# Key tiles rotated by one on even cores instead of swapped in pairs, in a decoder layer on eight cores

### Which function is being tuned?

```python
# fox: full causal, s += c_q - c_k with c = cumsum(log_sigmoid(f_logit + b_f))
# window: kpos <= qpos and qpos - kpos < 512, s += bias[bucket(qpos - kpos)]
# selected: 16 blocks of 64 keys by importance, same bias; bucket 31 from distance 128 on
def compress_blocks(kv, pe, w1, w2):          # 255 blocks of 32 keys, stride 16
    blk = kv[:, idx] + pe[:, None, :]
    return jax.nn.silu(blk @ w1) @ w2
# compressed: softmax(q kc * SCALE + bias[bucket(qpos - cmp_end)]), and its sums rank the blocks
```

### Which lines change?

Keys are now rotated: odd cores keep token order, even cores have all tiles moved up by one place (the last one stands first). The core's own tile is then always the second of its pair, at place 2g + 1. Place 0 on even cores holds a tile that lies ahead of all queries there; it is shut out by -BIG in the forget sums, by a factor 0 in the window and by a memset of -1 in the selected branch. The compression input stays in rotated order: the shift by 8 blocks is made in the second layer, with weights multiplied by the 0/1 vector. Window tiles start at 2g - 3 instead of 2g - 4, only one fox tile is masked, selected tiles are multiplied by a bias from 2g instead of 2g - 1 on.

```diff
-def swap_tiles(a, par):
-    if par == 0:
-        return a
-    v = a.reshape(*a.shape[:-1], -1, 2, 128)
-    return v[..., ::-1, :].reshape(a.shape)
+def turn_tiles(a, par):
+    return a if par else np.roll(a, 128, axis=-1)
...
-            elif ph == "win" or j >= 2 * g - 1:
+            elif ph == "win" or j >= 2 * g:
                 later(3, ("pm", g, ph, j))
...
-    return list(range(2 * g + 2)), [j for j in range(2 * g - 4, 2 * g + 2) if j >= 0], list(range(2 * g + 2))
+    return list(range(2 * g + 2)), [j for j in range(2 * g - 3, 2 * g + 2) if j >= 0], list(range(2 * g + 2))
...
-                    edge = j >= 2 * g
+                    edge = j == 2 * g + 1
```

The bias tables at the start (TensorE), and how the compressed branch's table now goes through DRAM (SyncE); the broadcast moves from after group 1 to after group 3:

```diff
-        for n in range(3):
-            i_ = mm(e, bank(n + 1)[0:8, 0:512], tblf[0:33, :], ohw[0:33, n * 512:(n + 1) * 512], True, True)
...
-        for k in range(25):
-            i_ = mm(e, bank(0)[:, k * 8:(k + 1) * 8], ohc[0:33, k * 128:(k + 1) * 128], tbld[0:33, :], True, True)
+        mm(e, bank(1)[0:8, 0:512], tblf[0:33, :], ohw[0:33, 0:512], True, True)
+        mm(e, bank(2)[0:8, 0:256], tblf[0:33, :], ohw[0:33, 512:768], True, True).then_inc(*t_w.up("w"))
+        mm(e, bank(3)[0:8, 0:384], tbld[0:33, :], ohs[0:33, :], True, True).then_inc(*t_w.up("s"))
+        mm(e, bank(4)[0:8, 0:512], tbld[0:33, :], ohc[0:33, :], True, True).then_inc(*t_w.up("c"))
...
+            if j == 8:
+                e.wait_ge(*st_row.at("c"))
+                for qh in range(8):
+                    src = bass.AP(rows_c, 7 - qh, [[32, 16], [512, 8], [1, 25]])
+                    e.dma_start(out=BAx[16 * qh:16 * qh + 16, :, :], in_=src).then_inc(*ld_ba.up(qh, 16))
...
-            if stl == 1:
-                e.wait_ge(*st_row.at("s"))
+            if stl == 3:
+                e.wait_ge(*st_row.at("c"))
...
-                            in_=rows_dram[:, 0:1536].rearrange("h (o n) -> h o n", o=1).broadcast_to([8, 128, 1536])).then_inc(*st_bc.up("w", 16))
+                            in_=rows_w.rearrange("h (o n) -> h o n", o=1).broadcast_to([8, 128, 768])).then_inc(*st_bc.up("w", 16))
```

SyncE also issues the first two x tiles ahead of the tables instead of behind them. The compression tiles in the projection stage, on ScalarE and VectorE:

```diff
-                    e.activation(sv[:, :, 1, :], ov[:, :, 0, :], AF.Copy, scale=c01[:, 1:2])
-                    e.activation(sv[:, :, 0, :], ov[:, :, 1, :], AF.Copy, scale=c01[:, 1:2]).then_inc(*a_swp.up((stl, n)))
+                if n == 5:
+                    e.activation(VCTb[:, :, stl * 32:(stl + 1) * 32], o.rearrange("p (b l) -> p l b", l=16), AF.Copy).then_inc(*a_fmA.up((stl, n)))
...
-                    dst = (KCTb if n == 4 else VCTb)[:, :, stl * 32:(stl + 1) * 32].rearrange("p l b -> p b l")
-                    v.scalar_tensor_tensor(dst, o.rearrange("p (b l) -> p b l", l=16), c01[:, 0:1], swp.rearrange("p (b l) -> p b l", l=16),
-                                           ALU.mult, ALU.add).then_inc(*a_fmD.up((stl, n)))
+                if n == 4:
+                    v.tensor_copy(KCTb[:, :, stl * 32:(stl + 1) * 32], o.rearrange("p (b l) -> p l b", l=16)).then_inc(*a_fmD.up((stl, n)))
```

At the end of the projection stage, on VectorE, the position inputs of the compression are converted ahead of the last copies, and the forget sums (now five doubling steps instead of a chain of 16) come behind them; on TensorE the second layer has twice the matmuls:

```diff
-                if stl == 7 and n == 8:
-                    forget_sums(v)
...
+        v.wait_ge(*c_pe.at(0))
+        v.tensor_copy(peW[:, 0, :], bank(2)[:, 0:2]).then_inc(*c_peW.up(0))
+        forget_sums(v)
...
-            for hc in range(2):
-                i_ = mm(e, bank(0)[:, 0:255], W2K2[:, hc, :], a1T[:, g, hc, 0:255], hc == 0, hc == 1)
+            for w in range(2):
+                c0 = 8 - 8 * w
+                for hc in range(2):
+                    i_ = mm(e, bank(0)[:, 0:255], W2Kp[:, w, hc, :], a1T[:, g, hc, c0:c0 + 255], (w, hc) == (0, 0), (w, hc) == (1, 1))
```

More of the change, by code:

```diff
@@ L78, in make_consts @@
     ind[np.arange(4096) // 64, np.arange(4096)] = BIG
[L79 to L83, removed]
+    c["ind"] = turn_tiles(ind, par)
+    dw = np.arange(768) - 127
     c["ohw"] = _onehot_or_off(dw, (dw >= 0) & (dw < 512))
-    ds = np.concatenate([a * 128 + m for a in away_s])
+    ds = np.arange(384) - 127
     c["ohs"] = _onehot_or_off(ds, ds >= 0)
-    q = np.arange(128)
-    dc = np.concatenate([par * 128 + q - 16 * (k - 10) - 31 for k in range(25)])
+    r, m = np.divmod(np.arange(512), 32)
+    dc = 16 * (31 - m) + r - 384 + 129 + 128 * par
     c["ohc"] = _onehot_or_off(dc, dc >= 0)
@@ L332, in _program @@
     identb = A0.get([128], BF16)
-    mb = [A0.get([128], BF16) for _ in range(2)]
+    mb0 = A0.get([128], BF16)
     gat = A0.get([8], F32)
@@ L354, in _program @@
     R0 = A0.cur
[L357 to L360, removed]
+    AT_ = Alloc(tables_lo, kf_end)
+    ohc = AT_.get([512], F32)
+    ohw = AT_.get([768], F32)
+    ohs = AT_.get([384], F32)
     tblf = AT_.get([8], F32)
@@ L402, in _program @@
     bfrep = AC2.get([8], F32)
-    duo = AC2.get([16, 8], F32)
+    pre = [xns[0].bitcast(F32)[:, i * 256:i * 256 + 256].rearrange("p (j h) -> p j h", h=8) for i in range(2)]
     AO = Alloc(R0, ebw_lo)
@@ L575, in sp @@
     def sp(e):
-        e.dma_start(out=gat, in_=D["gat"][:, :]).then_inc(*ld_gain.up("gat", 16))
-        e.dma_start(out=gml, in_=D["gml"][:, :]).then_inc(*ld_gain.up("gml", 16))
-        e.dma_start(out=c01, in_=D["c01"][:, :]).then_inc(*ld_gain.up("c01", 16))
+        for j in range(2):
+            e.dma_start(out=xts[j], in_=xf_v[j]).then_inc(*ld_x[j].up(j, 16))
         e.dma_start(out=tblf[0:32, :], in_=D["tbl"][:, :]).then_inc(*ld_t.up("tbl", 16))
@@ L584, in sp @@
         e.dma_start(out=ohc[0:33, :], in_=D["ohc"][:, :]).then_inc(*ld_t.up("ohc", 16))
-        for j in range(2):
-            e.dma_start(out=xts[j], in_=xf_v[j]).then_inc(*ld_x[j].up(j, 16))
-        for j in range(2, 5):
+        e.dma_start(out=gat, in_=D["gat"][:, :]).then_inc(*ld_gain.up("gat", 16))
+        e.dma_start(out=gml, in_=D["gml"][:, :]).then_inc(*ld_gain.up("gml", 16))
+        e.dma_start(out=c01, in_=D["c01"][:, :]).then_inc(*ld_gain.up("c01", 16))
+        for j in range(2, 6):
             e.wait_ge(*a_xn.at(j - 2))
             e.dma_start(out=xts[j % 2], in_=xf_v[j]).then_inc(*ld_x[j % 2].up(j, 16))
[L590 to L594, removed]
+        e.wait_ge(*t_x.at("s"))
+        e.dma_start(out=rows_w, in_=roww[0:8, :]).then_inc(*st_row.up("w", 16))
+        e.dma_start(out=rows_s, in_=rows_[0:8, :]).then_inc(*st_row.up("s", 16))
+        e.wait_ge(*t_row.at())
+        e.dma_start(out=rows_c.ap(), in_=rowc[0:8, :]).then_inc(*st_row.up("c", 16))
+        for j in range(6, 32):
             e.wait_ge(*a_xn.at(j - 2))
             e.dma_start(out=xts[j % 2], in_=xf_v[j]).then_inc(*ld_x[j % 2].up(j, 16))
+            if j == 8:
[3 more added lines that the diff above has]
+                    e.dma_start(out=BAx[16 * qh:16 * qh + 16, :, :], in_=src).then_inc(*ld_ba.up(qh, 16))
         e.wait_ge(*a_xn.at(31))
@@ L612, in sp @@
         e.wait_ge(*st_bc.at("s"))
-        for k in range(3):
-            src = bass.AP(ebs_s, k * 256 + 127, [[767, 128], [128 * 768, 8], [1, 128]])
+        for k in range(5):
+            src = bass.AP(ebs_w, (4 - k) * 128 + 127, [[767, 128], [128 * 768, 8], [1, 128]])
+            e.dma_start(out=EBW[:, k, :, :], in_=src).then_inc(*ld_eb.up(("w", k), 16))
+        for k in range(2):
+            src = bass.AP(ebs_s, (1 - k) * 128 + 127, [[383, 128], [128 * 384, 8], [1, 128]])
             e.dma_start(out=EBS[:, k, :, :], in_=src).then_inc(*ld_eb.up(("s", k), 16))
-        for k in range(6):
-            src = bass.AP(ebs_w, k * 256 + 127, [[1535, 128], [128 * 1536, 8], [1, 128]])
-            e.dma_start(out=EBW[:, k, :, :], in_=src).then_inc(*ld_eb.up(("w", k), 16))
         e.wait_ge(*st_q.at(7))
@@ L818, in act @@
         norm_act(e, 1)
-        for n in range(3):
[L821 to L826, removed]
+        e.wait_ge(*t_w.at("w"))
+        e.activation(roww[0:8, 0:512], bank(1)[0:8, 0:512], AF.Exp)
+        e.activation(roww[0:8, 512:768], bank(2)[0:8, 0:256], AF.Exp).then_inc(*t_x.up("w"))
+        e.wait_ge(*t_w.at("s"))
+        e.activation(rows_[0:8, :], bank(3)[0:8, 0:384], AF.Exp).then_inc(*t_x.up("s"))
         norm_act(e, 2)
@@ L842, in act @@
             tsl = slice(stl * 512, (stl + 1) * 512)
-            for n in (1, 3, 4, 5, 7, 9, 11, 13, 15):
+            for n in range(1, 16, 2):
                 o = bank(2 + n % 4)
                 e.wait_ge(*a_fm.at((stl, n)))
[L846 to L853, removed]
-                    e.activation(sv[:, :, 1, :], ov[:, :, 0, :], AF.Copy, scale=c01[:, 1:2])
-                    e.activation(sv[:, :, 0, :], ov[:, :, 1, :], AF.Copy, scale=c01[:, 1:2]).then_inc(*a_swp.up((stl, n)))
+                if n == 5:
+                    e.activation(VCTb[:, :, stl * 32:(stl + 1) * 32], o.rearrange("p (b l) -> p l b", l=16), AF.Copy).then_inc(*a_fmA.up((stl, n)))
                 elif n < 8:
                     dst = {1: KF[:, 1, tsl], 3: KF[:, 3, tsl], 7: KW[:, tsl]}[n]
-                    if n == 1 and stl == 0:
-                        e.wait_ge(*st_row.at("s"))
                     e.activation(dst, o, AF.Copy).then_inc(*a_fmA.up((stl, n)))
@@ L864, in act @@
```

(51 more changed lines are left out.)

143 lines of the change are left out of this document (76 added, 67 removed).

### Where does the old version spend its time?

The page is one execution under the profiler, slowest core; times in us unless marked ns, Lnnn a source line. Parts: engine busy times, 40 slices in busy tenths (PEclk is TensorE's granted clock), DMA queues, the critical chain, the costliest instruction groups (busy, mean ns, idle before and its releaser), DMA issues.

```text
span 1822.0 us, 40825 instructions; the slowest of 8 cores (1816.1 to 1822.0 us)
## 1 busy us (share of the span) xinstructions
PE 1599.5 (88%) x14652; PEld 901.4 (49%) x14652; DVE 834.4 (46%) x1654; ACT 973.3 (53%) x1542; POOL 194.4 (11%) x246
## 2 busy tenths in 40 slices
PE   5979999778788888787878788999999999899897
PEld 3545665645555555555545554444444444444343
DVE  1434544466676766757565652332340440540422
ACT  3435554178888989898979793332230330330311
POOL 3000002101111111101010101222100000000000
PEclk9989999869999999998989898999999999999898
DMA  9673334922323232323232368210365375374453
GB/s 175 139 173 91 94 105 76 145 33 50 50 50 56 44 67 37 61 37 61 37 61 37 55 165 236 70 47 0 99 190 175 104 205 154 123 196 121 134 151 108
DMA packets 150566, 182.63 MB, mean 100 GB/s; under 512 B 60313, under 2 KB 116385, under 8 KB 148163
## 3 DMA queue, kind: packets, MB, share of 16 engines
q1 hardware_dynamic: 129940, 130.46, 25.1%
q0 software_dynamic: 20432, 49.56, 16.9%
HBM read 195.40 MB, written 50.89 MB: 135 GB/s over the span
## 4 chain that ended last, share of the span: by engine, by line
PE 68%; ACT 13%; issue 7%; DVE 6%; DMA 3%; SPq 1%; DVEq 0%; ACTq 0%; POOL 0%; POOLq 0%
PE pair L982 67%; ACT arena L894 10%; ACT arena L907 2%; DVE arena L1446 2%; DMA arena<-xf 1%; DMA out<-arena 1%; PE pair L991 1%; SPq L672 1%; DMA arena<-ohc 1%; PE pair L1187 1%; PE pair L1222 0%; ACT arena L956 0%; DVE arena L1479 0%; DMA arena<-h_own 0%; DVE arena L1486 0%
## 5 line engine op out<-in xcount | busy, mean ns | idle before, releaser
L982 PE MATMUL pair<-arena 128*128 128x65 bf16 (+10 forms) x13936 | 1563.4, 273 | 185.8 <-ACT arena L894 90.5
L982 PEld LDWEIGHTS pair<-arena 128*128 128x128 bf16 (+2 forms) x13936 | 855.3, 101 | 866.2 <-issue 334.6
L894 ACT ACTIVATE arena<-pair 128x1024 bf16<-128x1024 f32 x634 | 615.9, 1035 | 89.2 <-PE pair L982 85.3
L928 ACT ACTIVATE arena<-pair 128x512 f32<-128x512 f32 x128 | 76.0, 597 | 311.1 <-PE pair L982 307.2
L1446 DVE TENSOR_TENSOR arena<-arena 128x520 bf16<-128x520 bf16 x272 | 188.1, 728 | 5.6 <-PE pair L982 3.6
L1615 DVE SCALAR_TENSOR_TENSOR arena<-pair,arena 128x512 bf16<-128x512 f32 x128 | 87.9, 689 | 118.5 <-ACT arena L928 118.5
L1585 DVE TENSOR_TENSOR arena<-pair,arena 128x512 f32<-128x512 f32 x32 | 20.6, 686 | 199.8 <-PE pair L982 199.8
L1598 DVE TENSOR_TENSOR arena<-pair,arena 128x512 f32<-128x512 f32 x32 | 22.1, 691 | 117.8 <-PE pair L982 117.8
L788 POOL DMA_DIRECT2D wf_bf<-wf x64 | 31.8, 498 | 348.1 <-ACT arena L894 338.8
L916 ACT ACTIVATE arena<-pair 128x512 f32<-128x512 f32 x32 | 19.1, 597 | 92.1 <-PE pair L982 92.0
L1486 DVE CAST arena<-arena 128x508 bf16<-128x508 f32 (+15 forms) x32 | 15.5, 484 | 100.4 <-ACT arena L907 100.4
(11 more groups left out here) (138 smaller groups left out, 804.9 us busy)
## 6 DMA issues: line engine op xcount, KB each, us to landing
arena<-wf_bf SPq DMA_DIRECT2D x256, 128.0 KB, 3.2
arena<-wf_bf SPq DMA_DIRECT2D x128, 256.0 KB, 4.4
arena<-xf SPq DMA_DIRECT2D x32, 512.0 KB, 4.7
wf_bf<-wf POOLq DMA_DIRECT2D x64, 256.0 KB, 4.0
arena<-xo SPq DMA_DIRECT2D x16, 512.0 KB, 5.5
out<-arena SPq DMA_DIRECT2D x16, 512.0 KB, 2.8
h_own<-arena POOLq DMA_DIRECT2D x8, 512.0 KB, 6.1
q_own<-arena POOLq DMA_DIRECT2D x8, 512.0 KB, 3.4
```

The lines of the kernel that those rows point to most:

```text
L894: e.activation(Pts[n % 9], scores(u)[:, :], AF.Exp, scale=SCALE).then_inc(*e_ex.up(u))
L928: e.activation(sqr[n % 2], bank(2 + ffc % 4)[:, 0:512], AF.Square).then_inc(*g_sq.up(n))
L982: return e.matmul(o, lhsT, rhs, start=first, stop=last, skip_group_check=True)
```

### How long did it take before?

| what | before |
|---|---|
| time, median of 3 | 1830.59 us |
| span of the profiled execution, slowest core (core 7) | 1822.0 us |
| spans of the eight cores | 1816.1 to 1822.0 us |
| mean granted TensorE clock | 0.944 to 0.947 of full speed |
| TensorE / ScalarE / VectorE busy | 1599.5 / 973.3 / 834.4 us |
| exponentials of attention | first starts 369.0 us, last 1100.6 us |
| TensorE / ScalarE busy in 500 to 700 us | 167.2 / 179.8 us |
| broadcast of the window bias rows | issued 78.4 us, landed 35.7 us later |

### Did it help?

Change in run time: -1.2%.

The kernel after takes 1807.46 us (median, 1806.07 to 1810.6 us) against 1829.51 us for the kernel before in the same comparison: a ratio of 0.9878, 95% interval 0.986 to 0.9896. It is faster by 22 us; 42 us were forecast, and 1807.46 us lies just above the range of 1770 to 1807 us. The profiled execution of the kernel after took 1808.62 us with a span of 1807.1 us on its slowest core, core 2; the cores lie between 1790.8 and 1807.1 us, where those of before lay between 1816.1 and 1822.0 us.

The account below looks back on a forecast made before the run. The prediction took TensorE to set the pace in projection and ScalarE's exponentials in attention; gains of 15 + 6 + 7 + 6 + 4 + 7 = 45 us, taken as 42, gave 1830.6 - 42 = 1788.6 us, range 1770 to 1807 us.

Parts of the forecast that it names:

- a next limit: Whole kernel: some of the summed 45 us will meet the next limit, so 42 us is taken.
- The price of a window unit: Attention, window branch: one tile lost in 14 of 16 slots, 14 units of 1.1 us, about 15 us gained.
- its case for a slower kernel: Later broadcast and bias gather delay x tiles, clock drops, attention doesn't shorten: about 1838 us; slower by over 0.3%: 0.02.
- The mask that fox lost: Attention, fox: one of two masked tiles per slot loses its mask; half of 12.4 us of TensorE counted, 6 us.
- The selected branch: Attention: fewer selected-branch multiplications on VectorE are off the path; no gain counted.
- The start: Before projection: four wider bias-table matmuls replace 60; projections can start about 12 us earlier, key weights limit it to 7 us.
- The wait for an x tile: Projection: 9.9 us wait falls in the bias-row broadcast, which gets half as large and moves later; 6 us gained.
- The compression tiles: Projection: the 2497 ns merges of compression tiles become copies, gaining 4 of the 4.9 us.
- The end of the projection stage: New order hides 5.3 and 4.0 us waits for forget sums and position vector; second-layer matmuls cost about 2; net 7 us.

### Why the gain was half of the forecast: the window tiles were worth their price, and fox gave most of it back

The kernel got 22 us faster where 42 us were forecast (a sum of 45 us, less 3 us for a next limit). The main cause of the shortfall: the 14 dropped window units save 16.0 us in the window branch, and the fox branch (the forgetting attention), which was forecast to get 6 us shorter, gets 12.5 us longer (340.5 to 353.0 us), because the steps of the compressed branch, a chain of waits between TensorE, VectorE and ScalarE that runs beside the other branches, have one unit less to hide under in 14 of the 16 slots. With that branch left out of both kernels, fox takes 288.0 us before and 289.2 us after, and attention gets 13.9 us shorter by the change; with it only 6.3 us shorter. Point by point:

- **The price of a window unit, 14 x 1.1 us = 15 us: right where it was read.** The window branch went from 94.3 to 78.3 us. That this comes off the time of attention was the step that failed. The prediction took attention as paced by ScalarE, 1.16 us per unit against an exponential of 1.035 us, so that each unit less was worth its share. But the difference was not evenly spread: 27 units of 2 us or more (up to 6.4 us) held 47 of the 75 us above 1.035 us per unit before, and after, 28 such units hold 61 of 84 us. On core 0 ScalarE was idle for 89.1 us of attention before and is for 96.6 us after. TensorE's waits for the compressed branch's steps and for the output copy went from 10.9 to 22.5 us there. With the window tile put back alone, the window branch took 16.9 us more, fox 13.7 us less and attention only 9.0 us more. Chain waits stood in the prediction only in its case for a slower kernel, at about 1838 us; no term of its sum had them.
- **The mask that fox lost, 6 us: worth nothing.** The prediction let half of the matmuls' 12.4 us count because two masked tiles in a row were to outrun the exponential. With the 32 matmuls of 388 ns put back, the kernel took 1807.96 us against 1807.46 us, fox 353.0 us in both; the last three fox units of 15 slots, where these matmuls lie, took 58.7 us with them and 57.7 us without.
- **The selected branch, left out of the sum, gave 3.8 us** (298.8 to 295.0 us). No kernel was run on why.
- **The start, 7 us: right, 8.7 us.** The first projection starts 14.1 us earlier (about 12 us were expected) and then waits for the key weights, which land at about 41 us, so that group 1 ends 8.7 us earlier. The 60 matmuls that the prediction read in the row are the 30 of the program, two records each; the four that remain have 8. Its start of the first projection, 40.4 us, is that of core 7; the median over the cores is 38.5 us.
- **The wait for an x tile, 6 us: right in its cause, too large.** The stalled group took 13.7 us longer than its neighbours before (48.2 against 34.5 us) and 9.5 us longer after (43.6 against 34.1 us): 4.2 us. The broadcast was halved and moved, and the stall moved with it, from group 2 to group 4. Cut into four pieces, it goes: the group takes 34.2 us and the kernel 1799.88 us. The Trainium skill says of this, in "DMA: Bandwidth & Descriptors", section "Issuing engines are not separate DMA queues", that transfers started by different engines run on the same 16 DMA engines and interleave; the trace agrees, since SyncE's x tile took 15.9 us instead of 4.1 us beside GpSimd's broadcast.
- **The compression tiles, 4 us: 2.4 us** (34.5 to 34.1 us in each of six groups).
- **The end of the projection stage, 7 us: missed, 0.9 us.** Group 8 is 8.7 us shorter, as the waits for the forget sums (5.3 us) and their train are gone. But the prediction counted nothing for the loads behind the projection. The compression network takes 7.3 us longer and its second layer 0.5 us: its weights w1v are issued at a fixed place behind the projection, and TensorE now reaches them before they land. A wait of 4.5 to 9.4 us by core is new, and one of up to 3.2 us for w1k.

The wait for w1v on core 4: its load before (first and last issue; us from issue to landing, shortest, median, longest):

```profile
L773 POOL DMA_DIRECT2D arena<-w1v x8: 682/732/764, 320.4 to 325.1; - x8
...
DMA to landing us min/median/max: 7.2/11.7/16.4
```

and after:

```profile
L779 POOL DMA_DIRECT2D arena<-w1v x8: 684/728/761, 305.6 to 310.3; - x8
...
  PE pair L976: 6.9, 1
...
DMA to landing us min/median/max: 9.0/13.7/21.7
```

The matmuls of the compression's first layer over all blocks start 25.4 us earlier than before (317.2 against 342.6 us, median cores), but these weights are issued only 15 us earlier, and the slowest piece takes 5.3 us longer to land. The first bias tile is now issued 3.2 us behind the last piece of w1v on core 0 (309.7 against 306.5 us), where it was 15.6 us behind (341.5 against 325.9 us). That the bias tiles slow w1v is read from the trace alone; no kernel was run on it.

The terms measured are 16.0 us ahead of attention (24 forecast) and 6.3 us in it (21 forecast), 22 us in all. So 14.7 us of the gap between sum and measurement lie in attention and 8.0 us ahead of it, 6.1 us of these at the end of the projection stage.

It mattered that every engine took its instructions in their order. In slot 14 of the kernel after (core 0), the transposes of the output were done at 928.8 us, but VectorE copied them only at 934.12 us, because a cast ahead of the copy stood until 929.81 us for ScalarE and nine short steps lay between; and TensorE could not start ready products behind the transposes that waited for the copy. The Trainium skill, "PSUM — Partial Sum Buffer", section "Engine vs sequencer instructions", says that the queues of ScalarE, VectorE and GpSimd are strictly first in, first out, and that matmuls start and complete in program order; the trace agrees, with TensorE idle for 2.13 us in this place while ScalarE had no scores to work on for 2.99 us.

Putting the compressed branch's steps back where they stood before the change, with the window tile still out, shows that the order alone is no cure: fox fell from 353.0 to 344.4 us, the window branch rose from 78.3 to 87.4 us, and the kernel took 1813.11 us. With this order TensorE also waits 7.0 us for the scaling of the fox values on core 0, against 0.8 us.

Two things stay open. How much of the waits' cost is the wait itself and how much the lower clock that goes with it: in fox, TensorE was at 1.2 GHz for 104 us before and 129 us after (median cores), 64 us and 67 us without the compressed branch, and 108 us with the window tile put back, where fox took 339.3 us. A long fox branch and a long time at the low clock come together, and so they do by core: after the change, the core with 130 us at 1.2 GHz in attention needs 724.1 us for it, the one with 175 us needs 733.8 us. No kernel parted the two. And whether another placing of the chain's steps would cash the remaining units; only one other was tried.

### What carries over to other kernels?

When units of work are dropped from a stretch in which a second chain of steps is hidden, price them with that chain in view: ask what it waits for in the shorter stretch, and look at single units, not at the mean, since a mean of 1.16 us against a busy time of 1.035 us can come mostly from a few units (here 27 of 2 us or more). When an early stage gets faster, check every load that is issued at its end: a wait for an engine (5.3 us) can turn into one for a transfer (up to 9.4 us). Halving and moving a burst of DMA moved the stall here; cutting it into pieces between the steady loads took it away.

### What did the runs show of the hardware?

- 32 matmuls of 512 columns, 12.4 us by their durations, put onto a TensorE that is busy for some 80% of attention, moved the kernel by 0.5 us, inside the scatter of its executions (1802.39 to 1813.35 us). The time at the lower clock was 123 us instead of 129 us in fox and 130 us instead of 146 us in attention.
- A broadcast of 1.5 MB and one of 0.75 MB within DRAM, issued together, took 27.2 us to land and made an x tile of 512 KB take 15.9 us instead of 4.1 us. Cut into quarters, each quarter of the 1.5 MB landed in about 6 us, each of the 0.75 MB behind it in 11 to 15 us, no x tile of that time took over 7.7 us, and no group was delayed.
- The compressed branch, 39.7 us of ScalarE's time and 130.8 us of VectorE's, costs 94 to 102 us of attention, and without it the time at the lower clock in attention falls from 135 to 72 us (before) and from 146 to 74 us (after).
- The kernel's time is that of its slowest core, and the cores of one execution end apart: by 13.8 to 19.7 us in the four executions after the change, by 5.9 us in the profiled execution before it and by 10.0 to 16.6 us in others of the same kernel.
